# Residual stored in the tail and added to by the experts, a layer end of three engines, and the second modulation between the first layer's experts

**Profile.** The page is one execution under the profiler, slowest core; times in us unless marked ns, Lnnn a source line. Parts: engine busy times, 40 slices in busy tenths (PEclk is TensorE's granted clock), DMA queues, the critical chain, the costliest instruction groups (busy, mean ns, idle before and its releaser), DMA issues. The chain is left out here.

```text
span 4711.5 us, 61866 instructions
## 1 busy us (share of the span) xinstructions
PE 4282.7 (91%) x27077; PEld 3721.2 (79%) x27077; DVE 1328.3 (28%) x3076; ACT 693.3 (15%) x1727; POOL 82.2 (2%) x68
## 2 busy tenths in 40 slices
PE   8899988899959999999993899999969999999991
PEld 4667775586539999999991788888539999999991
DVE  5324452343460000000006432532480000000005
ACT  0122221100321111111110211111221111111110
POOL 0000000000000000000000000000000000000000
PEclk8999999999979999999996899999989999999996
DMA  7310001121317777777768201000406777777773
GB/s 280 116 63 30 21 4 32 63 93 56 139 58 271 280 279 275 272 281 277 281 221 318 97 23 41 27 23 18 166 34 254 276 277 273 280 277 274 276 278 102
DMA packets 148471, 790.12 MB, mean 168 GB/s; under 512 B 14696, under 2 KB 51208, under 8 KB 102314
## 3 DMA queue, kind: packets, MB, share of 16 engines
q1 hardware_dynamic: 138986, 752.60, 43.0%
q0 software_dynamic: 9216, 33.56, 3.4%
HBM read 729.92 MB, written 56.20 MB: 167 GB/s over the span
## 5 line engine op out<-in xcount | busy, mean ns | idle before, releaser
L1640 PE MATMUL PS<-arena 128*128 128x144 f32 x11264 | 1441.1, 286 | 6.5 <-ACT arena L1669 6.5
L1640 PEld LDWEIGHTS PS<-arena 128*128 128x128 f32 x11264 | 1406.5, 190 | 7.3 <-ACT arena L1669 7.3
L1625 PE MATMUL PS<-arena 128*128 128x144 f32 x5632 | 742.2, 286 | 0.0
L1625 PEld LDWEIGHTS PS<-arena 128*128 128x128 f32 x5632 | 711.5, 190 | 0.0
L1735 DVE TENSOR_TENSOR arena<-PS,arena 128x144 f32<-128x144 f32 x352 | 108.3, 308 | 1999.2 <-ACT arena L1693 1999.2
L1693 ACT ACTIVATE arena<-PS 128x144 f32<-128x144 f32 x352 | 102.1, 290 | 1637.0 <-PE PS L1640 1637.0
L1938 PE MATMUL PS<-arena 128*128 128x256 f32 x1152 | 263.4, 388 | 21.1 <-DVEq L2191 11.0
L1938 PEld LDWEIGHTS PS<-arena 128*128 128x128 f32 x1152 | 222.3, 195 | 53.0 <-issue 22.5
L1288 PE MATMUL PS<-arena 128*128 128x512 f32 x576 | 258.9, 604 | 5.4 <-POOLq L183 5.0
L525 ACT ACTIVATE arena<-PS,arena 128x128 f32<-128x128 f32 (+1 forms) x480 | 176.2, 470 | 253.5 <-PE PS L1593 134.3
L1288 PEld LDWEIGHTS PS<-arena 128*128 128x128 f32 x576 | 109.0, 194 | 131.8 <-issue 130.7
(11 more groups left out here) (300 smaller groups left out, 3530.1 us busy)
## 6 DMA issues: line engine op xcount, KB each, us to landing
arena<-expert_panels SPq DMA_DIRECT2D x352, 1536.0 KB
arena<-ada_w SPq DMA_DIRECT2D x12, 4096.0 KB, 15.8
arena<-odd_w_in SPq DMA_DIRECT2D x16, 1024.0 KB, 5.4
arena<-hgrn_w SPq DMA_DIRECT2D x20, 512.0 KB, 4.0
arena<-filter_spectra SPq DMA_DIRECT2D x36, 256.0 KB, 2.7
mid_rows<-arena SPq DMA_DIRECT2D x18, 512.0 KB, 2.9
arena<-h_rows SPq DMA_DIRECT2D x18, 512.0 KB, 4.3
filter_spectra<-arena SPq DMA_DIRECT2D x16, 512.0 KB, 2.7
```

What stands on the lines that cost most here:

```text
L1625: m = pe.matmul(PS[:, m_ // 3, m_ % 3 * SLOTS:m_ % 3 * SLOTS + SLOTS], s.w2[n % RING][:, m_ * P:(m_ + 1) * P], s.hid[:, f, :], start=f == ...
L1640: m = pe.matmul(PS[:, 6 + n % 2, q * 256:q * 256 + SLOTS], s.w13[n % RING][:, q, k, :], s.xs[e % 2][:, k, :], start=k == 0, stop=k == KD - 1)
```

**Timings so far.**

| what | before |
|---|---|
| median of 3 executions | 4712.13 us (4711.06 to 4713.08) |
| the profiled execution's own time | 4713.36 us |
| its span | 4711.5 us |
| granted TensorE clock, mean over the span | 0.952 |
| TensorE (PE) busy | 4282.7 us, 91% |
| VectorE (DVE) busy | 1328.3 us, 28% |
| ScalarE (ACT) busy | 693.3 us, 15% |
| GpSimd (POOL) busy | 82.2 us, 2% |
| moved by DMA | 790.12 MB, 168 GB/s in the mean |

**Task.**

```python
for l in range(DEPTH):                                     # DEPTH = 2
    sh1, sc1, g1, sh2, sc2, g2 = modulation(cond, ada_w[l], ada_b[l])   # silu(cond) @ w + b, in six parts
    u = h * (1.0 + sc1) + sh1
    mix = ...                                              # a mixer, another one in each layer
    h = layer_norm(DN_ALPHA * h + g1 * mix, ln_g[l, 0], ln_b[l, 0])
    u = h * (1.0 + sc2) + sh2
    h = layer_norm(DN_ALPHA * h + g2 * ec_moe(u, moe_router[l], moe_w1[l], moe_w3[l], moe_w2[l]),
                   ln_g[l, 1], ln_b[l, 1])

def ec_moe(h, router, w1, w3, w2):
    aff = softmax(h @ router, over tokens)
    gate, idx = lax.top_k(aff, cap)                        # cap tokens for each expert
    xs = h[bidx, idx]
    hid = silu(xs @ w1) * (xs @ w3)
    out = (hid @ w2) * gate[..., None]
    return jnp.zeros_like(h).at[bidx, idx].add(out)
```

**Patch.** In the tail, GpSimd now computes ALPHA times the normed rows with their gain and bias, and these are stored into `yD` in place of the zeros. Panels 2 and 3 are loaded before the tail ends, and so are the rows of the second gate. VectorE takes an expert's output out of PSUM in place of ScalarE, and multiplies by both gates. What the experts leave in `yD` is then the whole input of the second norm. `MoeEnd` computes only that norm: statistics and gain on VectorE, subtraction and scaling on ScalarE, the bias on GpSimd, with three buffers in and three out. The context tile comes first, from SBUF. The wait for the last scatter moves from the end of `Experts` to the queue of `MoeEnd`. The second modulation is cut into twelve halves of 2 MB, each computed after the first half of an expert panel's work, from panel 20 on, every twelve panels; its columns are turned at panels 164 and 168. In both layers the gain and bias of the second norm are loaded behind the last panels.

```diff
+        class ModulationBeside(Modulation):
+            FIRST, EVERY = 20, 12
...
+            def turns(s):
+                return [s.FIRST + 12 * s.EVERY + 4 * b for b in range(2)]
+            def step(s, n):
+                m, rest = divmod(n - s.FIRST, s.EVERY)
+                return m if rest == 0 and 0 <= m < 12 else None
+            def load_half(s, sp, m):
+                q, kh = divmod(m, 2)
+                if m:
+                    sp.wait_ge(s.used, m)
+                sp.dma_start(s.W, I["ada_w"][s.l, kh * 512:(kh + 1) * 512, q * D:(q + 1) * D]
+                             .rearrange("(k p) n -> p k n", p=P)).then_inc(s.wl, 16)
+            def rows_half(s, pe, m):
+                q, kh = divmod(m, 2)
+                if m == 0:
+                    pe.wait_ge(s.cond, 1)
+                if q and kh == 0:
+                    pe.wait_ge(s.evac, q)
+                pe.wait_ge(s.wl, 16 * (m + 1))
+                for k in range(4):
+                    for j in range(4):
+                        i = pe.matmul(PS[32 * j:32 * j + 32, 5, 0:256], s.condp[:, 4 * kh + k, :],
+                                      s.W[:, k, j * 256:(j + 1) * 256], start=kh == 0 and k == 0, stop=kh == 1 and k == 3)
+                i.then_inc(s.used, 1)
...
+            def add_bias(s, dve, q):
+                if q == 0:
+                    dve.wait_ge(s.bl, 16)
+                dve.wait_ge(s.used, 2 * q + 2)
+                dve.tensor_tensor(s.row[:, q, :], PS[:, 5, 0:256], s.row[:, q, :], ALU.add).then_inc(s.evac, 1)
...
         class Tail:
...
-                sp.wait_ge(s.zok, 1)
-                for t in range(NL):
-                    sp.dma_start(yD[t * P:(t + 1) * P, :], s.zero).then_inc(s.zst, 16)
+                for i, n in enumerate(("ln_g", "ln_b")):
+                    sp.dma_start(s.ln[:, i, :], I[n][s.l, 0:1, :].to_broadcast((P, D))).then_inc(s.ll, 16)
                 for n in range(2):
                     s.experts.load(sp, n)
                 for i in range(NT):
@@ -1277,8 +1333,31 @@
                     sp.dma_start(mD[t * P:(t + 1) * P, :], s.h[:, t, :]).then_inc(s.hs, 16)
                     if i + 3 < NT:
                         sp.dma_start(s.x[i % 3], rows_of(ORDER[i + 3], s.l)).then_inc(s.xl[i % 3], 16)
-                sp.wait_ge(s.zst, 16 * NL)
+                    if i:
+                        sp.wait_ge(s.rr, i)
+                        t = ORDER[i - 1]
+                        sp.dma_start(yD[t * P:(t + 1) * P, :], s.res[(i - 1) % 2]).then_inc(s.rs[(i - 1) % 2], 16)
+                sp.wait_ge(s.ge, 2 * NT)
+                sp.wait_ge(s.rr, NT)
+                s.experts.load_rest(sp)
+                for b in range(2):
+                    sp.wait_ge(s.rs[b], 16 * NL // 2)
                 sp.wait_ge(s.hs, 16 * NT)
+            def pool(s, pool):
+                pool.wait_ge(s.ll, 32)
+                pool.tensor_scalar(s.ln, s.ln, ALPHA, None, ALU.mult).then_inc(s.rm, 1)
+                pool.wait_ge(s.rm, 1)
+                for i in range(NT):
+                    h = s.h[:, ORDER[i], :]
+                    r = s.res[i % 2] if i < NL else s.experts.res_ctx
+                    pool.wait_ge(s.na, i + 1)
+                    pool.wait_ge(s.nd, i + 1)
+                    if 2 <= i < NL:
+                        pool.wait_ge(s.rs[i % 2], 16 * (i // 2))
+                    pool.tensor_tensor(r, h, s.ln[:, 0, :], ALU.mult).then_inc(s.rm, 1)
+                    pool.wait_ge(s.rm, i + 2)
+                    pool.tensor_tensor(r, r, s.ln[:, 1, :], ALU.add).then_inc(s.rr, 1)
...
         class Experts:
...
+            def load_rest(s, sp):
                 for n in range(2, RING):
                     s.load(sp, n)
-                for i, n in enumerate(("ln_g", "ln_b")):
-                    sp.dma_start(s.ln[:, i, :], I[n][s.l, 0:1, :].to_broadcast((P, D))).then_inc(s.ll, 16)
+                for c in range(2):
+                    sp.dma_start(s.g2[:, c, :], modD[s.l, c:c + 1, 5 * D:6 * D].to_broadcast((P, D))).then_inc(s.gl, 16)
+            def sync(s, sp):
+                if s.beside:
+                    s.beside.load_bias(sp)
                 for n in range(RING, E_N * KF):
                     s.load(sp, n)
+                    if s.beside:
+                        m = s.beside.step(n + RING)
+                        if m is not None:
+                            s.beside.load_half(sp, m)
+                        if n == s.beside.FIRST + 12 * s.beside.EVERY + 2 * RING:
+                            s.beside.store(sp)
+                    if n >= E_N * KF - len(s.preload):
+                        dst, src = s.preload[n - E_N * KF + len(s.preload)]
+                        sp.dma_start(dst, src).then_inc(s.pl, 16)
+                if s.preload:
+                    sp.wait_ge(s.pl, 16 * len(s.preload))
...
                         pool.wait_ge(s.sc, 16 * e)
                     pool.indirect_dma_start(yD, bass.IndirectOffsetOnAxis(s.idx[:, e:e + 1], 0), s.out, None,
                                             compute_op=ALU.add).then_inc(s.sc, 16)
-                pool.wait_ge(s.sc, 16 * E_N)
...
                                 m = pe.matmul(PS[:, 6 + n % 2, q * 256:q * 256 + SLOTS], s.w13[n % RING][:, q, k, :],
                                               s.xs[e % 2][:, k, :], start=k == 0, stop=k == KD - 1)
                         m.then_inc(s.ab, 1)
+                        if s.beside:
+                            m = s.beside.step(n)
+                            if m is not None:
+                                s.beside.rows_half(pe, m)
+                            if n in s.beside.turns():
+                                s.beside.turn_columns(pe, s.beside.turns().index(n))
...
-            def take_out(s, act, e):
-                g = s.gate[:, e:e + 1]
+            def take_out(s, dve, e):
                 if e:
-                    act.wait_ge(s.sc, 16 * e)
-                act.wait_ge(s.tf, e + 1)
-                act.activation(s.out[:, 0:512], PS[:, 3, :], ACT.Copy, scale=g).then_inc(s.te, 1)
-                act.activation(s.out[:, 512:1024], PS[:, 4, :], ACT.Copy, scale=g).then_inc(s.te, 1)
+                    dve.wait_ge(s.sc, 16 * e)
+                dve.wait_ge(s.tf, e + 1)
+                for n in range(2):
+                    dve.scalar_tensor_tensor(s.out[:, n * 512:n * 512 + 512], PS[:, 3 + n, :], s.gate[:, e:e + 1],
+                                             s.g2[:, 0, n * 512:n * 512 + 512], ALU.mult, ALU.mult).then_inc(s.te, 1)
...
             def dve(s, dve, ch):
-                dve.wait_ge(s.ll, 32)
+                if s.beside:
+                    s.beside.zero_cond(dve)
+                dve.wait_ge(s.gl, 32)
                 for e in range(E_N):
                     for f in range(KF):
                         n = e * KF + f
@@ -1736,82 +1825,108 @@
                                           ALU.mult).then_inc(s.hd, 1)
                         if f == 0 and e:
                             s.keep_ctx(dve, e - 1)
-                    if e < NT:
-                        s.residual(dve, ch, e)
+                            s.take_out(dve, e - 1)
+                        if s.beside:
+                            m = s.beside.step(n - 1)
+                            if m is not None and m % 2:
+                                s.beside.add_bias(dve, m // 2)
+                            if n - 1 in s.beside.turns():
+                                s.beside.take_columns(dve, ch, s.beside.turns().index(n - 1))
                 s.keep_ctx(dve, E_N - 1)
+                s.take_out(dve, E_N - 1)
+                dve.wait_ge(s.yf, 1)
+                for n in range(2):
+                    m = dve.tensor_tensor(s.yc[:, n * 512:(n + 1) * 512], PS[:, n, :], s.g2[:, 1, n * 512:(n + 1) * 512], ALU.mult)
+                ch.link(m)
+                dve.tensor_tensor(s.yc, s.yc, s.res_ctx, ALU.add)
...
         class MoeEnd:
...
+            def source(s, i):
+                return s.y[(i - 1) % 3] if i else s.yc
+            def load(s, sp, i):
+                t = s.TILES[i]
+                sp.dma_start(s.source(i), yD[t * P:(t + 1) * P, :]).then_inc(s.yl[(i - 1) % 3], 16)
             def sync(s, sp):
...
+                sp.wait_ge(s.scattered, 16 * E_N)
+                for i in range(1, 4):
+                    s.load(sp, i)
+                for i in range(NT):
+                    sp.wait_ge(s.na, i + 1)
+                    if 1 <= i and i + 3 < NT:
+                        s.load(sp, i + 3)
+                    if i < NT - 1:
+                        sp.wait_ge(s.done, i + 1)
+                    else:
+                        sp.wait_ge(s.last, 1)
+                    t = s.TILES[i]
...
+                    sp.dma_start(dst, s.o[i % 3]).then_inc(s.sv[i % 3], 16)
+                for b in range(3):
+                    sp.wait_ge(s.sv[b], 16 * 3)
...
             def act(s, act, ch):
+                for i in range(NT):
```

(129 more changed lines are left out.)

96 lines of the change are left out of this document (21 added, 75 removed).

**Estimate beforehand.** TensorE was taken to bound the experts, VectorE alone the layer ends. From 4712 us, 66 and 44 us off for the ends and 19 us on for the modulation gave 4621 us, range 4600 to 4652.

**Effect.** The edit saved 2.2% of the run time.

The changed kernel takes 4608.47 us (median of 4, 4606.97 to 4612.79) against 4711.6 us of the kernel before (also the median of 4; the 4712.13 us above is that of three of them), a ratio of 0.978 with a 95% interval of 0.9768 to 0.9793: 103 us less. The profiled execution has a span of 4606.3 us, 105.2 us less than before's 4711.5. Times in the views are counted from the span's start, and the granted clock is given as a share of the full one.

The account below looks back on a forecast made before the run.

Parts of the forecast that it names:

- The ends were to lose 66 and 44 us: Both layer ends: 4.1 us a tile, 45 us an end, taking 66 us from the first and 44 from the second.
- VectorE alone bounded both ends: At each layer's end VectorE bounds the kernel alone, one tile at a time; the old ends lasted 111 and 89.5 us.
- The modulation was to cost 18 us among the experts and its transposes 1: Second modulation, now between experts where TensorE is always busy: 18 us for its matmuls, 1 us for the transposes.
- the halving: Modulation's 384 matmuls: 36.6 us in the layer end at clock near 0.6, half of that, 18 us, at full clock.
- The weights were to fit between the panels: Experts: the modulation's 25 MB of weights fit, as the DMA engines are 0.75 busy at 273 GB/s.
- the stalls of 11 us at each half block: Strongest way to slower: twelve 2 MB half blocks delay panels, TensorE dry 11 us each; 132 us more, about 4753 us.
- GpSimd's residual in the tail and the earlier loads of panels were to cancel: Tail and first gather: residual may delay 1 to 2 us a layer, earlier loads give it back; together nothing.
- GpSimd's addition, for which there was no row: Layer ends: if it set 6 us a tile, both ends cost 17 us more each, about 4655 us.

**Why the prediction was right, and where its terms were off.**

**The main cause.** The kernel gained 103 us because its two layer ends, in which TensorE had little or nothing to do, shrank from 111.3 and 89.5 us to 41.2 and 40.2 us. VectorE sets the pace of the second layer's end before, and of both ends after. A tile of 128 rows took 8.28 us of its instructions in the old second end and now takes 3.57: the gate (two of 0.69 us) and the residual (1.23) went to the experts' output and the tail, the subtraction and scaling (0.81) to ScalarE, the bias (1.23) to GpSimd, and these add up to 4.65 of the 4.7 us. Putting parts back shows it. With the bias on VectorE again the tiles took 4.65 us and the kernel 4621.9; with the scaling too, 5.43 us and 4638.6 (one run). The old first end had a second limit just under the first: with the short norm, but the second layer's modulation put back beside it, it still took 107.2 of its 111.3 us, set by the loads of 25 MB of weights. It shrank because the modulation left it as well, and that cost 26.3 us among the experts.

**The ends were to lose 66 and 44 us: right, a little too small.** They lost 70.1 and 49.3. I had estimated 4.1 us a tile and 45 us an end; measured were 3.57 and 40 to 41. That VectorE alone bounded both ends was right for the second only, as said above; the sum took the modulation out of the first end as well, so its figure did not suffer.

**The modulation was to cost 18 us among the experts and its transposes 1: too low.** The first layer's experts grew by 26.3 us. The step that failed is the halving: I took the 36.6 us that the 384 matmuls took in the layer end, at a granted clock near 0.6, and halved them for the full clock. It was my estimate, and no run shows a factor of two between the stages. They took 23.2 us. From 0.6 to 1.00 the clock rises by a factor of 1.7 and not 2. The six blocks in the old end each began at 0.50 and got 1.00 some microseconds later, so part of their time had already run at the full clock. The first block, for instance, ran at 0.50 until 2507.26 and at 1.00 from 2507.70 to its end at 2508.75. The first 44 matmuls of one block, then all six blocks (64 matmuls each) of the kernel before (length, busy time of PE, PEld, DVE, ACT and POOL, granted clock, DMA share, GB/s):

```profile
2502.60:2507.26 4.66, 4.66 (x44) 2.46 (x48) 2.86 (x3) 0.00 (x0) 0.00 (x0) 0.50 1.03 409
...
2502.60:2508.75 6.15, 6.15 (x64) 3.10 (x64) 2.86 (x3) 0.00 (x0) 0.00 (x0) 0.59 1.03 409
2513.05:2519.09 6.04, 6.04 (x64) 2.74 (x64) 3.44 (x5) 0.00 (x0) 0.00 (x0) 0.60 1.02 415
2525.84:2532.31 6.47, 6.47 (x64) 3.31 (x64) 3.96 (x5) 0.00 (x0) 0.00 (x0) 0.56 1.02 415
2541.24:2546.85 5.61, 5.61 (x64) 2.95 (x64) 5.17 (x8) 0.20 (x1) 0.00 (x0) 0.64 0.29 83
2561.27:2567.10 5.83, 5.83 (x64) 2.98 (x64) 3.94 (x5) 0.00 (x0) 0.00 (x0) 0.62 0.98 349
2577.10:2583.54 6.44, 6.44 (x64) 3.25 (x64) 3.76 (x5) 0.17 (x1) 0.00 (x0) 0.56 0.21 85
```

Length times clock is about 3.6 us in every one of the six, so here the time does go with the clock: 36.6 us at a mean of 0.59 make 21.6 us at the full clock (an estimate). Most of the other 1.6 us goes with cutting six bursts into twelve: a burst of 32 took 1.93 us in the trace after and one of 64 took 3.66 us in the trace of before, both at 1.00, so two halves take 0.20 us more than a whole and six pairs 1.2 us (an estimate). The trace of before also had the right price as it stood, in the first layer's own modulation at its start. Five of its six blocks ran at 1.00 and took 3.66 us each; the first took 5.52 us. One of the five, and then the groups of instructions from 10 to 170 us:

```profile
72.80:76.46 3.66, 3.66 (x66) 2.05 (x65) 1.29 (x2) 0.59 (x1) 0.00 (x0) 1.00 0.18 59
```

```profile
L254 PE MATMUL PS<-arena 128*32 128x256 f32 x384 | 23.8, 404 | 0.0
```

In the trace after, the distance between one expert matmul group and the next grows from 5.88 to 7.94 us around a half block, 2.06 us twelve times, which is 24.7 of the 26.3 us. The transposes add 0.4 us at each of their two places, 0.9 us in all and near the 1 us reckoned; in the old end the eight took 1.09 us. With the modulation put back beside the layer end the experts gave back 25.4 us.

**The weights were to fit between the panels: right.** TensorE was at work in 1087.67 of 1089.00 us in the experts, with a DMA share of 0.79, so the stalls of 11 us at each half block, which were to be the way to a slower kernel, did not come. What the move bought was measured with the modulation put back beside the layer end: 4649.0 us, 40.6 more, 5 to 10 of it due to one late load of that arrangement (an estimate). The end then took 107.2 us, so in the first layer the short norm alone would have saved some 4 us there. The move alone was not run; the old second end, the same long norm without a modulation, took 89.5 us, which would save 22 us of 111.3 and cost 26 among the experts (an estimate). Only both together free that time: 70.1 us won in the end, 26.3 paid in the experts.

**GpSimd's residual in the tail and the earlier loads of panels were to cancel: wrong, by 10 us in the kernel's favour.** The loads of two panels and of the gate's rows, which no longer run beside the first gather of an expert's rows, are worth 11.7 us over both layers in the traces, and 11.3 us when they alone were put back (4619.8 us). I had put them at 1 to 2 us a layer. The first layer's gather now lands 5.6 us after its issue, before 11.6. The stretches that end with the tails grew by 1.4 and 0.4 us, which is within what they differ by from run to run, so no cost of the residual in the tail is shown.

**GpSimd's addition, for which there was no row, might have set a pace of 6 us a tile: it did not.** It takes 2.34 us and begins right behind the gain, so it runs beside the next tile's statistics, which are not held up by it (1.27 us, and 1.28 us with the bias on VectorE). Its last 0.3 us do hold up VectorE's operation on one element (0.34 us in place of 0.16).

The errors were 9 us (ends), 10 us (gathers, tails) and 2.5 us (outputs of the last expert, for which the sum had no term and whose cause was not tried) on one side and 7 us (modulation) on the other: the traces differ by 105.2 us where 91 were forecast, and the medians by 103. That is why the forecast of 4621 us was 12.5 us too high and the range held. Part of that is luck: without the modulation's 7 us the other way the kernel would have come out near 4601 us, at the very edge of the range.

**What to carry to other kernels.**

Where one engine works alone between long stretches bound by another, add up its instructions a tile and hand them to engines that idle there, or to earlier stages; as long as no two of them got in each other's way, that sum held here to a tenth of a microsecond. Then ask what else ends just under the old limit, as the loads of weights did in the first layer's end. Look, too, at which of VectorE's instructions GpSimd's part will run beside: beside the statistics, of one input, its addition cost nothing here (1.27 us for them, 1.28 us without it), and beside multiplications of two inputs it cost more than it brought (4681.8 us with it, 4673.0 us without, one run each). Take the price of a matmul from rows at the clock at which it will run; where it must be scaled, scale by the mean clock of just its own rows, for the stretch near 0.6 here was a mixture of 0.50 and 1.00. And look at what is in flight beside a short transfer that everything waits for.

**What the runs showed of the hardware.**

Some of VectorE's instructions with two inputs took longer beside GpSimd's additions of 128 x 1024. In the changed kernel a gain of 1.21 us took 3.26 us when it started 0.16 us after an addition of 2.34 us; the addition ended at 4600.70 us, and the gain 1.08 us after it. An instruction on one element took 0.34 in place of 0.16 us and ended with the addition. In the kernel with the residual work added back, two half-width multiplications took 3.43 us together, in place of 1.38 (two of 688 ns) with GpSimd idle. Beside those, GpSimd's addition took 2.66 us in the mean in place of 2.34, so it is held up too. BATCH_NORM_STATS2, with one input, took 1.27 us for its two beside the addition and 1.28 us without it. In the changed kernel's first tail, where GpSimd computes the residual, the SCALAR_TENSOR_TENSOR of 512 columns went from 688 to 849 ns in the mean.

The time of the narrow matmuls of the modulation (128 x 32 weights, 256 columns, four column groups in turn) went with the granted clock. At 0.50, 44 of them took 4.66 us, 106 ns each. Bursts of 64 in the old first end, each after 4 to 29 us in which TensorE waited, began at 0.50 and got 1.00 on the way: one took 5.61 us at a mean clock of 0.64, another 6.47 us at 0.56. At 1.00 throughout, a burst of 64 took 3.66 us (57 ns each) and one of 32 took 1.93 us (60 ns each).
